# Layer-norm statistics with the last chunk summed in PSUM by TensorE, and handled by thirds of the tokens

## The edit

The stepwise sums leave out the last chunk: GpSimd and VectorE add seven chunks (SUMMED) and TensorE adds the eighth in PSUM, `x[:, 7]` onto the sums of `sum_x`, and `sq` onto those of `sum_sq`. That makes 12 matmuls on `ones` a norm where there were 6. The second PSUM set's release is waited for only ahead of the `x[:, 7]` matmuls. The four steps behind the sums run in thirds of 344 tokens, each third with a semaphore count of its own, with Ln of all thirds ahead of Exp of all thirds; the mean's square is put into `sum_x` and no longer into `sq`. The loops of VectorE (`tail=True`) and GpSimd have their last pass written out behind the loop.

```diff
--- before.py
+++ after.py
@@ -548,7 +548,7 @@
             else:
                 loop(act, cnt, body)
 
-        def dve_stream(dve, name, evac=None, ahead=False):
+        def dve_stream(dve, name, evac=None, ahead=False, tail=False):
 
             g0, cnt = G0[name], G1[name] - G0[name]
             def body(i, last=False, ahead=False):
@@ -564,9 +564,9 @@
             if ahead:
                 body(0, ahead=True)
                 loop(dve, cnt - 1, lambda i: body(i + 1))
-            elif G1[name] == N_PAIRS:
+            elif G1[name] == N_PAIRS or tail:
                 loop(dve, cnt - 1, body)
-                body(cnt - 1, last=True)
+                body(cnt - 1, last=(G1[name] == N_PAIRS))
             else:
                 loop(dve, cnt, body)
 
@@ -1363,6 +1363,8 @@
 
 
 
+        SUMMED = DC - 1
+
         def dve_residual(alpha, ln=None, scaled=None):
 
             def evac(s, i, g):
@@ -1377,11 +1379,11 @@
                 else:
                     ins = dve.tensor_tensor(xm, xm, ps_set[s], ALU.add)
                 ins.then_inc(set_free[s], 1)
-                if ln is not None:
-                    m = DC * ln + 2 * i + s
-                    dve.wait_ge(sem("sum_x_ready"), DC * ln + 2)
-                    dve.wait_ge(sem("sq_ready"), m + 1)
-                    dve.wait_ge(sem("sq_used"), m + 1)
+                at_end = isinstance(i, int) and 2 * i + s == DC - 1
+                if ln is not None and not at_end:
+                    dve.wait_ge(sem("sum_x_ready"), SUMMED * ln + 2)
+                    dve.wait_ge(sem("sq_ready"), DC * ln + 2 * i + s + 1)
+                    dve.wait_ge(sem("sq_used"), SUMMED * ln + 2 * i + s + 1)
                     dve.tensor_tensor(sum_sq[:], sum_sq[:], sq[:], ALU.add).then_inc(sem("sq_used"), 1)
             return evac
 
@@ -1389,7 +1391,7 @@
             def evac(s, i, g):
                 act = nc.scalar
                 act.wait_ge(set_free[s], g + 1)
-                act.wait_ge(sem("sq_used"), DC * ln + 2 * i + s + 1)
+                act.wait_ge(sem("sq_used"), SUMMED * ln + 2 * i + s + 1)
                 settle(act)
                 act.activation(sq[:], chunk(x, 2 * i + s), ACT.Square).then_inc(sem("sq_ready"), 1)
             return evac
@@ -1410,44 +1412,59 @@
             then(pool.memset(sum_x[:], 0.0))
             then(pool.memset(sum_sq[:], 0.0))
 
-            def body(i):
-                for s in range(2):
-                    m = DC * ln + 2 * i + s
+            def body(i, sides=2):
+                for s in range(sides):
                     pool.wait_ge(set_free[s], g0 + i + 1)
-                    pool.wait_ge(sem("sum_x_ready"), m + 1)
+                    pool.wait_ge(sem("sum_x_ready"), SUMMED * ln + 2 * i + s + 1)
                     pool.tensor_tensor(sum_x[:], sum_x[:], chunk(x, 2 * i + s), ALU.add).then_inc(sem("sum_x_ready"), 1)
-            loop(pool, cnt, body)
+            loop(pool, cnt - 1, body)
+            body(cnt - 1, sides=1)
 
 
 
         def pe_norm(pe, ln, g_end):
-            pe.wait_ge(sem("sum_x_ready"), DC * (ln + 1) + 1)
+            def column_sums(bank, src, start, stop):
+                for t in range(NB):
+                    mm = pe.matmul(bank[:, t], ones[:], src[:, TB * t:TB * (t + 1)], start=start, stop=stop)
+                    if stop:
+                        mm.then_inc(sem("ln_sums"), 1)
+            pe.wait_ge(sem("sum_x_ready"), SUMMED * (ln + 1) + 1)
             pe.wait_ge(set_free[0], g_end)
+            column_sums(ps_set[0], sum_x[:], True, False)
             pe.wait_ge(set_free[1], g_end)
+            column_sums(ps_set[0], x[:, DC - 1], False, True)
+            pe.wait_ge(sem("sq_used"), SUMMED * (ln + 1) + 1)
+            column_sums(ps_set[1], sum_sq[:], True, False)
+            pe.wait_ge(sem("sq_ready"), DC * (ln + 1))
+            column_sums(ps_set[1], sq[:], False, True)
+
+        def third(ap, t):
+            return ap[:, TB * t:TB * (t + 1)]
+
+        def act_norm_stats(act, ln):
+            n = 2 * NB * ln
             for t in range(NB):
-                mm = pe.matmul(ps_set[0][:, t], ones[:], sum_x[:, TB * t:TB * (t + 1)], start=True, stop=True)
-            mm.then_inc(sem("ln_sums"), 1)
-            pe.wait_ge(sem("sq_used"), DC * (ln + 1) + 1)
+                act.wait_ge(sem("ln_sums"), n + t + 1)
+                act.activation(third(sum_x, t), ps_set[0][:, t], ACT.Square, scale=1.0 / D).then_inc(sem("ln_act_step"), 1)
+            then = chain(act, "act")
             for t in range(NB):
-                mm = pe.matmul(ps_set[1][:, t], ones[:], sum_sq[:, TB * t:TB * (t + 1)], start=True, stop=True)
-            mm.then_inc(sem("ln_sums"), 1)
-
-        def act_norm_stats(act, ln):
-            act.wait_ge(sem("ln_sums"), 2 * ln + 1)
-            act.wait_ge(sem("sq_used"), DC * (ln + 1) + 1)
-            act.activation(blocks(sq[:]), ps_set[0], ACT.Square, scale=1.0 / D).then_inc(sem("ln_act_step"), 1)
-            act.wait_ge(sem("ln_dve_step"), 2 * ln + 1)
-            chain(act, "act")(act.activation(sum_sq[:], sum_sq[:], ACT.Ln, bias=eps[:, 0:1]))
-            act.activation(sum_sq[:], sum_sq[:], ACT.Exp, scale=-0.5).then_inc(sem("ln_act_step"), 1)
+                act.wait_ge(sem("ln_dve_step"), n + t + 1)
+                ins = act.activation(third(sum_sq, t), third(sum_sq, t), ACT.Ln, bias=eps[:, 0:1])
+            then(ins)
+            for t in range(NB):
+                act.activation(third(sum_sq, t), third(sum_sq, t), ACT.Exp, scale=-0.5).then_inc(sem("ln_act_step"), 1)
 
         def dve_norm_stats(dve, ln):
-            dve.wait_ge(sem("ln_act_step"), 2 * ln + 1)
-            dve.wait_ge(sem("ln_sums"), 2 * ln + 2)
-            dve.scalar_tensor_tensor(out=blocks(sum_sq[:]), in0=ps_set[1], scalar=1.0 / D, in1=blocks(sq[:]),
-                                     op0=ALU.mult, op1=ALU.subtract).then_inc(sem("ln_dve_step"), 1)
-            dve.wait_ge(sem("ln_act_step"), 2 * ln + 2)
-            dve.scalar_tensor_tensor(out=blocks(sum_x[:]), in0=ps_set[0], scalar=-1.0 / D, in1=blocks(sum_sq[:]),
-                                     op0=ALU.mult, op1=ALU.mult).then_inc(sem("ln_dve_step"), 1)
+            n = 2 * NB * ln
+            for t in range(NB):
+                dve.wait_ge(sem("ln_act_step"), n + t + 1)
+                dve.wait_ge(sem("ln_sums"), n + NB + t + 1)
+                dve.scalar_tensor_tensor(out=third(sum_sq, t), in0=ps_set[1][:, t], scalar=1.0 / D, in1=third(sum_x, t),
+                                         op0=ALU.mult, op1=ALU.subtract).then_inc(sem("ln_dve_step"), 1)
+            for t in range(NB):
+                dve.wait_ge(sem("ln_act_step"), n + NB + t + 1)
+                dve.scalar_tensor_tensor(out=third(sum_x, t), in0=ps_set[0][:, t], scalar=-1.0 / D, in1=third(sum_sq, t),
+                                         op0=ALU.mult, op1=ALU.mult).then_inc(sem("ln_dve_step"), 1)
 
 
 
@@ -1456,7 +1473,7 @@
             dve.tensor_tensor(xk, xk, sum_sq[:], ALU.mult).then_inc(sem("ln_scaled"), 1)
 
         def dve_norm_shift(dve, ln, k):
-            dve.wait_ge(sem("ln_dve_step"), 2 * ln + 2)
+            dve.wait_ge(sem("ln_dve_step"), 2 * NB * (ln + 1))
             dve.wait_ge(sem("ln_scaled"), DC * ln + k + 1)
             xk = chunk(x, k)
             dve.tensor_tensor(xk, xk, sum_x[:], ALU.add).then_inc(sem("ln_shifted"), 1)
@@ -1531,7 +1548,7 @@
 
         def pe_memory(pe, L, ln):
             pe.wait_ge(sem("mem_lo"), 2 * (L + 1))
-            pe.wait_ge(sem("ln_dve_step"), 2 * ln + 2)
+            pe.wait_ge(sem("ln_dve_step"), 2 * NB * (ln + 1))
             g0 = G0[f"mem{L}"]
             for q in range(2):
                 def body(i):
@@ -1895,7 +1912,7 @@
                                       hs[:, 0, ds(i, 1)].bitcast(F32).rearrange("p a n -> p (a n)"),
                                       ALU.subtract).then_inc(sem("ff_lo"), 1)
                 dve_stream(dve, f"gu{L}_{q}", evac, ahead=(q == 0))
-                dve_stream(dve, f"down{L}_{q}", dve_residual(q == 0, 3 * L + 2 if q == 2 else None))
+                dve_stream(dve, f"down{L}_{q}", dve_residual(q == 0, 3 * L + 2 if q == 2 else None), tail=(q == 2))
 
 
 
@@ -2723,7 +2740,7 @@
             for L in range(DEPTH):
                 if L == 0:
                     dve.wait_ge(sem("x_back"), 32)
-                    dve_stream(dve, "ab_out", dve_residual(True, 0))
+                    dve_stream(dve, "ab_out", dve_residual(True, 0), tail=True)
                 else:
                     dve_cd_in(dve)
                     dve_cd_prep(dve)
@@ -2737,7 +2754,7 @@
                 dve_memory(dve, L, 3 * L)
                 dve_stream(dve, f"xq{L}")
                 dve_cross(dve, L, XS_LO_MIXER[L])
-                dve_stream(dve, f"xo{L}", dve_residual(True, 3 * L + 1))
+                dve_stream(dve, f"xo{L}", dve_residual(True, 3 * L + 1), tail=True)
                 dve_norm(dve, 3 * L + 1)
                 dve_ff(dve, L)
```

## The computation

```python
def _ln(x, g, b):
    xf = x.astype(jnp.float32)
    mu = jnp.mean(xf, axis=-1, keepdims=True)
    var = jnp.mean(jnp.square(xf - mu), axis=-1, keepdims=True)
    return ((xf - mu) * lax.rsqrt(var + LN_EPS) * g.astype(jnp.float32) + b.astype(jnp.float32)).astype(x.dtype)

def _post(x, sub, g, b):
    return _ln(ALPHA * x + sub, g, b)
...
    for i in range(DEPTH):
        ...
        yp = _post(yp, mix_p, ln_mix_g[i], ln_mix_b[i])
        mk, mv = _mem_kv(mem_prompt, w_xk[i], w_xv[i])
        yp = _post(yp, _cross_attn(yp, mk, mv, w_xq[i], w_xo[i]), ln_x_g[i], ln_x_b[i])
        yp = _post(yp, _swiglu(yp, w_gate[i], w_up[i], w_down[i]), ln_ff_g[i], ln_ff_b[i])
        ...
```

## Baseline

| | us |
|---|---|
| median of 3 runs (lowest to highest) | 3813.38 (3809.86 to 3816.84) |
| the profiled execution, its own time | 3812.16 |
| its span in the profile | 3810.3 |
| busy: PE, PEld | 3362.8 (88%), 3179.9 (83%) |
| busy: DVE, ACT, POOL | 1462.5 (38%), 1001.6 (26%), 393.0 (10%) |
| mean granted clock of PE | 0.946 |

### One profiled run, no edit

One profiled execution on the slowest core, in us unless ns is written; L12 is line 12 of the kernel. 1 busy time (PEld: TensorE's weight loads), 2 busy tenths in 40 slices (PEclk: granted clock), 3 DMA queues, 4 the chain that ended last, 5 costly groups with the idle time before them and its releaser, 6 DMA issues.

```text
span 3810.3 us, 54393 instructions
## 1 busy us (share of the span) xinstructions
PE 3362.8 (88%) x21246; PEld 3179.9 (83%) x21246; DVE 1462.5 (38%) x2170; ACT 1001.6 (26%) x1311; POOL 393.0 (10%) x277
## 2 busy tenths in 40 slices
PE   7985779799899999999699967697999799999996
PEld 6973449698799999999689956696979799999996
DVE  1555454615442212123403457856144422122226
ACT  2123441514231011011313323434232311111112
POOL 1664102000200000001000023010001000000001
PEclk9986999999999999999899989899999899999997
DMA  4673752315111111111122114322261111111112
GB/s 135 208 241 103 234 150 61 116 61 205 44 36 47 44 44 44 44 44 39 48 76 63 53 50 150 121 73 80 79 227 39 35 48 44 44 44 44 44 38 56
DMA packets 366737, 319.80 MB, mean 84 GB/s; under 512 B 19681, under 2 KB 308882, under 8 KB 366212
## 3 DMA queue, kind: packets, MB, share of 16 engines
q1 hardware_dynamic: 346527, 295.66, 24.9%
q10 hardware_dynamic: 19940, 21.96, 1.7%
q0 software_dynamic: 144, 0.52, 0.0%
HBM read 287.69 MB, written 30.74 MB: 84 GB/s over the span
## 4 chain that ended last, share of the span: by engine, by line
PE 76%; DVE 10%; issue 4%; DMA 4%; ACT 3%; SPq 1%; POOL 1%; DVEq 0%; ACTq 0%; POOLq 0%
PE ps L325 65%; PE ps L1675 2%; DVE spl_w L310 1%; POOL kpage L1107 1%; DVE acc L2301 1%; PE ps L984 1%; DMA vpage<-in_cache_fox_v 1%; DVE x L1456 1%; PE ps L712 1%; PE ps L1653 1%; PE ps L1054 1%; PE ps L1034 1%; ACT x L1470 1%; SPq L1085 1%; DMA raw_w<-in_w_xv 1%
## 5 line engine op out<-in xcount | busy, mean ns | idle before, releaser
L325 PE MATMUL ps<-xs,spl_w 128*128 128x344 f32 x12456 | 1989.9, 322 | 44.0 <-DVE spl_w L310 25.5
L325 PEld LDWEIGHTS ps<-xs,spl_w 128*128 128x128 f32 x12456 | 1983.9, 190 | 47.0 <-DVE spl_w L310 27.5
L310 DVE TENSOR_TENSOR spl_w<-raw_w,spl_w 128x1024 fp32r<-128x1024 f32 x268 | 332.6, 1241 | 760.7 <-ACT spl_w L306 756.2
L325 PE MATMUL ps<-hs,spl_w 128*128 128x344 f32 x3168 | 515.7, 326 | 27.6 <-DVE hs L1894 27.6
L325 PEld LDWEIGHTS ps<-hs,spl_w 128*128 128x128 f32 x3168 | 514.2, 193 | 29.1 <-issue 29.1
L306 ACT CAST spl_w<-raw_w 128x1024 fp32r<-128x1024 f32 x268 | 279.3, 1042 | 393.3 <-PE ps L325 362.0
L1892 DVE TENSOR_TENSOR sum_x<-sq,ps 128x1032 f32<-128x1032 f32 x44 | 54.1, 1229 | 351.4 <-PE ps L325 351.4
L1410 POOL MEMSET sum_x<- 128x1032 f32 x6 | 5.8, 959 | 1666.4 <-DVE hs L1894 1452.5
L1876 ACT CAST hs<-sum_x 128x1032 f32 (+1 forms) x44 | 46.4, 1055 | 472.0 <-DVE sum_x L1892 472.0
L1107 POOL TENSOR_TENSOR kpage<-kpage,qb 128x1024 f32<-128x1024 f32 x64 | 155.6, 2456 | 99.4 <-DMA kpage<-in_cache_fox_k 99.2
L1376 DVE SCALAR_TENSOR_TENSOR x<-x,ps 128x1032 f32 (+1 forms) x48 | 58.9, 1228 | 268.2 <-PE ps L325 268.2
(11 more groups left out here) (366 smaller groups left out, 2885.9 us busy)
## 6 DMA issues: line engine op xcount, KB each, us to landing
kpage<-in_cache_fox_k SPq DMA_DIRECT2D x128, 256.0 KB, 3.4
vpage<-in_cache_fox_v SPq DMA_DIRECT2D x128, 256.0 KB, 3.0
raw_w<-in_w_gate SPq DMA_DIRECT2D x44, 512.0 KB, 3.8
raw_w<-in_w_up SPq DMA_DIRECT2D x44, 512.0 KB, 3.8
mkv<-in_cache_mem_k SPq DMA_DIRECT2D x16, 1024.0 KB, 8.2
raw_w<-in_w_down SPq DMA_DIRECT2D x32, 512.0 KB, 4.0
raw_w<-in_w_in_cd SPq DMA_DIRECT2D x28, 512.0 KB, 3.8
spill_d<-acc ACTq DMA_DIRECT2D x16, 516.0 KB, 2.7
```

Of the source, the lines that this page charges most:

```text
L310: dve.tensor_tensor(spl_w[:, s, 1], raw_w[:, s], spl_w[:, s, 0].bitcast(F32), ALU.subtract).then_inc(lo_ready, 1)
L325: mm = pe.matmul(ps[:, 3 * s + t, 0:width], spl_w[:, s, a, k], part[:, k, width * t:width * (t + 1)], start=(k == 0 and step == 0), stop=( ...
```

## Expected

The prediction took each norm's chain, from last projection tile to end of statistics, to count in full. Norms 1, 2 and 4 give 15 us, norm 5 3.6, norms 0 and 3 lose 1.2: 17.4 us saved, 3796 us, range 3787 to 3805.

## Timing with the edit

Run time stayed within half a per cent, down by 0.46%.

The changed kernel takes 3794.66 us (median of 6 runs, 3789.86 to 3800.82), the kernel before 3812.24 us beside it (3809.24 to 3816.84). The ratio is 0.9954, with a 95% interval of 0.9943 to 0.9965: 17.6 us, or 0.46%, faster.

What follows compares the result with a forecast made beforehand.

Steps and rivals of the forecast that it cites:

- The chain of a norm counts in full: At each norm: nothing else can run from the last projection tile to the end of the statistics.
- TensorE keeps its clock: Norm 1's sums: TensorE stays busy, twelve matmuls take 7.0 to 7.6 us and end 3.3 us sooner.
- The thirds: Behind the last sum: the chain takes about 4.4 us in place of 6.06, 1.7 us less.
- The parts that the forecast named: Behind the last sum: one third on VectorE, one on ScalarE, table load 1.28, three of Exp, one of VectorE.
- The price of small instructions: Steps behind the sums: a third may take 0.5 us, a third of 1.23 and 0.1 for overhead.
- Norms 1, 2 and 4: These three norms give 5 us each, from sums ending 3.3 us sooner and thirds returning 1.7.
- Norm 5: Its sums end near 3765.1 instead of 3767.02, which with the thirds gives 3.6 us.
- Norms 0 and 3: Sums behind the memory's turn end 2.3 us later, less 1.7 by thirds: 0.6 us lost each.
- the turn of the memory: Ahead of the sums in norms 0 and 3: starts about 1.2 us sooner, without VectorE adding the squares first.
- six more matmuls: In the sums of norms 0 and 3: the added matmuls cost 3.5 us.
- The sum: All six norms together: 15 + 3.6 - 1.2 = 17.4 us saved, nearly all of it arriving in the kernel's time.
- The way to a slower kernel: In each norm the clock falls anyway, sums end 3 us later, thirds return half: 3822 us; chance of slower 0.03.

## Looking back

### Why the prediction was right

The kernel became faster by 17.6 us (3812.24 to 3794.66; ratio 0.9954, 0.9943 to 0.9965). The main cause, in two halves that the runs separate: in the four norms that come straight behind a projection (1, 2, 4 and 5) TensorE no longer stands idle for 4 us ahead of the sums, and so keeps its clock, and in all six norms the steps behind the sums overlap by thirds. In the profiles the first is worth 12.90 us and the second 10.42; norms 0 and 3 give back 4.65 ahead of their sums. The forecast was 3796 us.

- **The chain of a norm counts in full.** The prediction held that nothing else can run between the last projection tile and the end of the statistics. The six stretches, each from the start of VectorE's last addition to `x` to the end of the statistics, got shorter by 18.67 us in the profiles, and the program by 17.6 (13.3 to 21.7 by the interval). No loss behind the norms shows, as each is followed by a stage that waits for it.
- **TensorE keeps its clock.** The forecast was 7.0 to 7.6 us for twelve matmuls in norm 1, where 4.07 us of idle time and six matmuls had taken 10.49. They took 7.11. The view by windows gives the clock (columns: start and end, length, busy time of PE, PEld, DVE, ACT and POOL, then the granted clock, the DMA share and GB/s), here for norm 1 of the changed kernel:

```profile
1022.00:1030.00 8.00, 7.39 (x27) 4.65 (x26) 3.99 (x5) 5.44 (x8) 0.00 (x0) 1.00 0.16 46
```

- **What the prediction did not separate.** It put down the gain ahead of the sums to the additions taken away and to the clock together. With seven useless matmuls put into the idle stretch of the kernel before, and GpSimd's addition and the wait for it left as they were, the sums ended 7.66 us after the last addition to `x` began, where it had been 9.05 to 10.69, and is 6.90 with the last chunk summed in PSUM. Over the four norms the clock is 9.84 us of the 12.90 saved ahead of the sums; the additions and waits that the sum in PSUM takes away are the other 3.1. The kernel with the useless matmuls was 0.26% faster than the one before (ratio 0.9974, 0.9963 to 0.9984). No run shows the reverse, the additions taken away with the clock left low.
- **The thirds.** 4.4 us were forecast from the last sum to the end, in place of 6.06, which is counted from the start of VectorE's step; from the end of the last sum it was 6.17. It is 4.43 in all six norms, 1.74 less. The parts that the forecast named add up to 4.28, not 4.4, and two misses cancel in part: the first step on VectorE, the one on ScalarE and the last on VectorE each took 0.62 or 0.63 us of the chain for the 0.5 named, and the three thirds of Exp together 1.25 for 1.5. On the kernel before, the thirds alone gave a ratio of 0.9973 (0.9963 to 0.9983), or 10.3 us (7.4 by the medians), and the changed kernel with the thirds undone stood at 0.9980 (0.9971 to 0.9989), 7.6 us below the kernel before. The price of small instructions was rightly low: a third takes VectorE 517 ns, the whole 1232. By the Trainium skill, "VectorE: DVE Perf Modes", in the section on the fixed extra latency per instruction, an fp32 add on VectorE takes (N + 151)/0.96 ns; an estimate from that page is 516 and 1232 ns for 344 and 1032 elements, and the trace agrees although the instruction here is another one.
- **Norms 1, 2 and 4** were to give 5 us each, and gave 5.17, 5.53 and 5.26. **Norm 5** was to give 3.6 and gave 3.88.
- **Norms 0 and 3** were to lose 0.6 us each: the turn of the memory starts 1.2 us sooner, six more matmuls cost 3.5, the thirds return 1.7. They lost 1.14 and 0.03. The turn did start 1.28 us sooner, and the thirds returned 1.74. The term that missed is the 3.5 for six more matmuls: in norm 0 the sums took 8.66 us for 4.50 before, 4.16 more, in norm 3 8.14 for 5.09, 3.05 more. TensorE had idled for 4.00 and 5.29 us ahead of the turn, and the clock was low when the sums began. The first group took 3.29 and 2.77 us to the start of the next (2.60 and 3.19 before), since the clock came back at different points. With these two norms summed as before, and the rest of the change in place, they took 17.40 and 17.80 us instead of 19.69 and 19.19: the sum in PSUM costs 3.7 us here, and the sign of the forecast is confirmed. What the whole kernel gains from that (22.3 us below the kernel before, where the changed kernel is 17.6 below) is not clear of the noise.
- **The sum** was 17.4 us, and the stretches gave 18.67. The step with the largest miss is norm 3, 0.6 us; together the small misses are 1.3 us. The way to a slower kernel, that the clock falls all the same, needs idle time ahead of the sums, and in four of six norms there was none left.

### What to carry to other kernels

Look at what stands ahead of a short run of matmuls on the critical path: if TensorE idled there for 4 us, the run may cost 1.4 to 1.8 times what it would otherwise (5.14 to 6.77 us here, against 3.74 with the gap filled), and the remedy is work that is ready, which need not be useful. Here a sum moved to TensorE saved mainly because it filled that gap; where TensorE waited for something else, the same move only made its queue longer. A chain of whole-tile steps between engines gets shorter by splitting once a part costs little more than its share (0.52 us for a third of 1.23), and with all Ln ahead of all Exp the split adds no table load (12 for the six norms before and after).

### What the runs showed of the hardware

- An idle stretch of 3.9 to 4.1 us on TensorE was enough in norms 1, 2, 4 and 5 of the kernel before for the sums behind it to start at the lower level. With the same stretch filled by matmuls, the granted clock was 1.00 throughout.
- The clock can also fall after the work has resumed. In the kernel before with the thirds alone, TensorE idled for 4.07 and 3.95 us ahead of the sums of norms 2 and 5, began them at a granted clock of 1.00, and fell to 0.50 about 1 us later. That the clock is full at the first matmul behind a gap does not mean that the gap was free.
- How much of the sums falls into the low level differs between norms and executions of like code: the six matmuls took 5.14 to 6.77 us in these four norms before, and with thirds alone norm 2 needed 9.35 us up to its sums, where the kernel before needed 10.69. With the clock held, the changed kernel took 6.90 us up to its sums in all four norms. Part of the gain is thus a varying cost that is gone.
